# Router logits with the weights stationary: 512 token columns through two 64-column tiles

## What was changed

The router's weights (128 features x 36 logits) become the stationary operand, and the 512 token columns of the half are streamed. Of the four feature slices of a block, the even ones write rows 0 to 35 of a bank and the odd ones rows 64 to 99, which are two 64-column tiles of the array. VectorE gathers both row ranges over the blocks in `by_expert` (128 x 512, its unused rows set to zero). At the end of the half four products, with `by_expert` stationary and `twice` (two stacked identities of 36 columns) streamed, add the two ranges and give a row for each token. VectorE's scaling by 1/rms reads that product from its bank, and stands after `second_norm(2)` instead of before it.

```diff
-        acc = sb("acc", [P, TT, G + E])
+        twice = sb("twice", [P, G + E])
...
+        by_expert = zv[:, (TT + 1) * BANK:(TT + 2) * BANK]
+        logit_rows = [slice(g, g + G + E) for g in (0, 64)]
...
+        r_zero, r_tok = sem("r_zero"), sem("r_tok")
...
+            do.then(tt(twice[:, :], ident[:, 0:G + E], ident[:, 64:64 + G + E], ALU.add))
...
                 def add_logits(n):
                     dve.wait_ge(r_lg, h * 4 + n + 1)
-                    part_ = ps[:, 4 if n % 2 == 0 else 0, 0:TT * (G + E)].rearrange("p (t n) -> p t n", t=TT)
                     if n == 0:
-                        ins = nc.vector.tensor_copy(acc[:, :, :], part_)
+                        dve.wait_ge(r_zero, 2 * h + 2)
                     else:
                         dve.wait_ge(r_acc, h * 4 + n + FREE_BANK)
-                        ins = tt(acc[:, :, :], acc[:, :, :], part_, ALU.add)
+                    for rows in logit_rows:
+                        part_ = ps[rows, 4 if n % 2 == 0 else 0, :]
+                        if n == 0:
+                            ins = nc.vector.tensor_copy(by_expert[rows, :], part_)
+                        else:
+                            ins = tt(by_expert[rows, :], by_expert[rows, :], part_, ALU.add)
                     ins.then_inc(r_acc, 1)
+
+                for rows in (slice(32, 64), slice(96, 128)):
+                    nc.vector.memset(by_expert[rows, :], 0.0).then_inc(r_zero, 1)
...
                 second_norm(1)
                 add_logits(3)
-                dve.wait_ge(r_acc, h * 4 + 4 + FREE_BANK)
-                do(tt(lg_all[:, bass.ds(before, TT), :], acc[:, :, :],
-                      rstd[:, 4:8].unsqueeze(2).to_broadcast([P, TT, G + E]), ALU.mult))
 
                 dve.wait_ge(x1_free, h + 1 + FREE_ROWS)
                 second_norm(2)
+                dve.wait_ge(r_tok, h + 1)
+                do(tt(lg_all[:, bass.ds(before, TT), :],
+                      ps[:, 1, 0:TT * (G + E)].rearrange("p (t n) -> p t n", t=TT),
+                      rstd[:, 4:8].unsqueeze(2).to_broadcast([P, TT, G + E]), ALU.mult))
                 second_norm(3)
...
                 def logits(n):
                     pe.wait_ge(r_cols, h * 16 + 4 * n + 4)
+                    x_cols = zv[:, 0:TT * BANK].rearrange("p (t a s) -> p a t s", t=TT, a=4)
+                    for a in range(4):
+                        last = mm(ps[logit_rows[a % 2], 4 if n % 2 == 0 else 0, :]
+                                  .rearrange("p (t s) -> p t s", t=TT),
+                                  rw[:, 4 * n + a, :], x_cols[:, a, :, :], start=a < 2, stop=a >= 2)
+                    last.then_inc(r_lg, 1)
+
+                def logits_by_token():
+                    pe.wait_ge(r_acc, h * 4 + 4 + FREE_BANK)
                     for t in range(TT):
-                        for a in range(4):
-                            last = mm(ps[:, 4 if n % 2 == 0 else 0, t * (G + E):(t + 1) * (G + E)],
-                                      tgrp[t][:, a * P:(a + 1) * P], rw[:, 4 * n + a, :],
-                                      start=a == 0, stop=a == 3)
-                    last.then_inc(r_lg, 1)
+                        last = mm(ps[:, 1, t * (G + E):(t + 1) * (G + E)], by_expert[:, t * P:(t + 1) * P],
+                                  twice[:, :], start=True, stop=True)
+                    last.then_inc(r_tok, 1)
...
                 columns(3)
                 logits(3)
+                logits_by_token()
```

## The computation

```python
D_MODEL, SEQ, N_GROUPS, E_PER_GROUP, N_EXPERTS, TOP_K = 2048, 1024, 4, 8, 32, 2

x = x + concat(pool(..), sgu(..), conv(..)) @ w_out      # x: 1024 x 2048, float32
h2 = rms_norm(x, norm_ffn)
x = x + hier_moe(h2, ...)                                # then a final rms_norm

def hier_moe(h, rg_w, rg_b, re_w, re_b, w1, w3, w2):
    lg = hf @ rg_w + rg_b                # 1024 x 4: the group, top 1 of a softmax
    le = hf @ re_w + re_b                # 1024 x 32: the experts, top 2 inside the group
    ...                                  # tokens sorted by expert, gated MLPs of 32 experts
```

## Baseline

| | |
|---|---|
| timed executions | 2497.53, 2497.85, 2497.96 us |
| span of the profiled execution | 2499.3 us |
| TensorE (PE) busy | 2271.8 us, 91%, 10402 matmul records |
| VectorE (DVE) busy | 1787.1 us, 72% |
| ScalarE (ACT) busy | 1330.3 us, 53% |
| chain that ended last | PE 74%, DMA 10%, DVE 6% |
| logits products (L1664) | 256 records, 35.1 us busy, mean 305 ns |

### Its profile

One profiled execution on the slowest core, in us unless ns is written; L12 is line 12 of the kernel. 1 busy time (PEld: TensorE's weight loads), 2 busy tenths in 40 slices (PEclk: granted clock), 3 DMA queues, 4 the chain that ended last, 5 costly groups with the idle time before them and its releaser, 6 DMA issues.

```text
span 2499.3 us, 32558 instructions
## 1 busy us (share of the span) xinstructions
PE 2271.8 (91%) x10402; PEld 1870.3 (75%) x10402; DVE 1787.1 (72%) x2052; ACT 1330.3 (53%) x1623; POOL 247.0 (10%) x338
## 2 busy tenths in 40 slices
PE   5999999996999999999479999999999999999950
PEld 4888878885788887888358888887778888877740
DVE  4588764224488967222768989888888988888857
ACT  4212253233222235222258888887788888887842
POOL 1000000000000000000321211112011111111100
PEclk8999999998999999999689999999999999999975
DMA  7333324315533322522899999999999999999987
GB/s 236 94 90 101 101 87 158 118 51 190 144 101 95 96 96 76 185 101 100 281 234 370 372 371 391 380 380 354 391 376 371 378 379 364 363 384 359 381 353 292
DMA packets 308900, 608.87 MB, mean 244 GB/s; under 512 B 15000, under 2 KB 130524, under 8 KB 281566
## 3 DMA queue, kind: packets, MB, share of 16 engines
q1 hardware_dynamic: 290686, 531.12, 60.9%
q0 software_dynamic: 16992, 68.51, 8.6%
q10 hardware_dynamic: 1152, 8.39, 0.8%
HBM read 569.28 MB, written 45.49 MB: 246 GB/s over the span
## 4 chain that ended last, share of the span: by engine, by line
PE 74%; DMA 10%; DVE 6%; issue 4%; ACT 3%; SPq 2%; POOL 1%; DVEq 0%; POOLq 0%; ACTq 0%
PE ps L1527 23%; PE ps L1529 23%; PE ps L1528 23%; DMA raw_more<-in_exp_w 5%; PE ps L1522 3%; SPq L418 2%; ACT w_hi L953 2%; PE ps L1664 1%; DMA raw<-in_exp_w 1%; DVE hid L1408 1%; DMA extra_d<-tab_i 1%; DMA spare_d<-ident 1%; DVE xT_lo L1399 1%; DVE w_lo L1421 1%; DMA h_d<-rows 1%
## 5 line engine op out<-in xcount | busy, mean ns | idle before, releaser
L1527 PE MATMUL ps<-w_hi,xT_hi 128*128 128x512 f32 x1024 | 407.8, 398 | 15.7 <-DVE w_lo L1421 13.9
L1529 PE MATMUL ps<-w_hi,xT_lo 128*128 128x512 f32 x1024 | 400.7, 391 | 0.0
L1528 PE MATMUL ps<-w_lo,xT_hi 128*128 128x512 f32 x1024 | 400.1, 391 | 0.0
L1033 DVE TENSOR_TENSOR w_lo<-raw,w_hi 128x1024 fp32r<-128x1024 f32 x176 | 209.1, 1221 | 241.7 <-ACT w_hi L751 241.0
L1527 PE MATMUL ps<-act_hi,w_hi 128*128 128x512 f32 x896 | 353.4, 394 | 8.4 <-DVE w_lo L1033 8.4
L1421 DVE TENSOR_TENSOR w_lo<-raw_high,w_hi 128x1024 fp32r<-128x1024 f32 x256 | 307.9, 1223 | 70.2 <-ACT w_hi L953 61.2
L1528 PE MATMUL ps<-act_lo,w_hi 128*128 128x512 f32 x896 | 350.3, 391 | 0.0
L1529 PE MATMUL ps<-act_hi,w_lo 128*128 128x512 f32 x896 | 350.2, 391 | 0.0
L751 ACT ACTIVATE w_hi<-raw 128x1024 fp32r<-128x1024 f32 x176 | 180.4, 1056 | 302.6 <-PE ps L1529 302.6
L1421 DVE TENSOR_TENSOR w_lo<-raw,w_hi 128x1024 fp32r<-128x1024 f32 x256 | 303.2, 1221 | 45.3 <-ACT w_hi L953 39.2
L1421 DVE TENSOR_TENSOR w_lo<-raw_more,w_hi 128x1024 fp32r<-128x1024 f32 x256 | 307.4, 1221 | 36.5 <-ACT w_hi L953 28.1
(11 more groups left out here) (271 smaller groups left out, 3150.1 us busy)
## 6 DMA issues: line engine op xcount, KB each, us to landing
raw<-in_exp_w SPq DMA_DIRECT2D x128, 1024.0 KB, 18.2
raw_more<-in_exp_w SPq DMA_DIRECT2D x128, 1024.0 KB, 16.8
raw_high<-in_exp_w SPq DMA_DIRECT2D x128, 1024.0 KB, 20.5
raw<-in_w_in SPq DMA_DIRECT2D x56, 1024.0 KB, 5.5
raw<-in_w_out SPq DMA_DIRECT2D x32, 1024.0 KB, 5.1
x_in<-in_x SPq DMA_DIRECT2D x8, 1024.0 KB, 12.5
mid<-in_x POOLq DMA_DIRECT2D x2, 4096.0 KB, 14.6
x_d<-mid POOLq DMA_DIRECT2D x8, 1024.0 KB, 5.3
```

The source lines that it names most:

```text
L1033: tt(w_lo[:, s, :], raw[:, c % RAW, j * UNIT:(j + 1) * UNIT], w_hi[:, s, :].bitcast(F32), ALU.subtract).then_inc(lo_ready, 1)
L1527: mm(out_, s_hi, m_hi, start=start, stop=False)
L1528: mm(out_, s_hi, m_lo, start=False, stop=False)
L1529: return mm(out_, s_lo, m_hi, start=False, stop=stop)
```

## A guess before measuring

The prediction took TensorE to set the pace in the out projection. From 2497.9 us it took 8 (tiles at once) and 3 (clock), added 2 (VectorE's tails): 2489 us, predicted as 2490 us, range 2484 to 2499.

## Timing with the edit

Run time stayed within half a per cent, down by 0.44%.

The changed kernel takes 2485.01 us (median of 11 runs; before, in the same comparison, 2497.53 us). The ratio of the comparison is 0.9956, 95% interval 0.9944 to 0.9967: 11 us faster, between 8 and 14 (the two medians by themselves lie 12.5 us apart). The span of its profiled execution is 2490.2 us, against 2499.3 us.

What follows compares the result with a forecast made beforehand.

Steps and rivals of the forecast that it cites:

- TensorE sets the pace in the output projection, so a shorter group comes off the span: Out projection: six logits groups, three per half, stand between TensorE's products with no wait in front; their shrinkage shortens the span.
- The two tiles run at once, likelier than not: Middle logits groups: the two 64-column tiles run at the same time, 1.3 us less each, 8 us for six; chance 0.6.
- the count of passes: Middle logits groups: with both tiles at once, in-order issue leaves about five pass lengths of eight, 2.1 us.
- The other case, serial tiles at the price of the old group: Middle logits groups: tiles run one after another, a group costs what the old one did; 2497 us in all.
- The clock: 3 of about 5 us come back: Behind three of six groups the granted clock falls, about 1.7 us each, 5 us in all; denser streaming saves 3 us.
- Each end of a half grows by 0.9 us, 2 us in all: Tails of both halves: VectorE adds two 512-column slices instead of one 144-column tile, about 0.9 us more each, 2 us back.
- The way to a slower kernel, serial tiles with a clock that falls behind all six groups: Middle groups and tails: serial tiles, 5 us of clock, 2 us more in each tail, 2505 us; chance of slower 0.04.

Runs made afterwards that it cites:

- the second trace: The changed kernel run and traced again with no edit, against the kernel before: ratio 0.9958 (0.9945 to 0.9972).

## Afterwards

### Why the prediction was right, and where it missed

The main cause of the 11 us is that the two column tiles of the array run at the same time in six groups of products that lie wholly on TensorE's path. A middle group took 3.49 us before and takes 1.94 us now, 6 x 1.55 = 9.3 us. With all four products put into one column tile the group took 3.64 us, and the stretch that holds the change (from the first half's pooling products to the first routing step, 939.2 us long) was 8.0 us longer than the changed kernel's; with the groups done twice it was 11.1 to 11.5 us longer. The second cause is the clock, about 4.8 us. What VectorE's longer ends of the halves gave back is 3.1 us in one trace and 3.8 us in another.

- **TensorE sets the pace in the output projection, so a shorter group comes off the span.** Right. With the six groups done twice, each took 3.65 us instead of 1.94, 10.3 us in all, and the stretch was 11.1 to 11.5 us longer.
- **The two tiles run at once, likelier than not.** Right, and more so than predicted. The step that failed in size was the count of passes: in-order issue was to leave five pass lengths of eight, 2.1 us for a group and 8 us for six. The records start in pairs, the group is four pass lengths of 0.43 us plus 0.2 us, and the term measured 9.3 us. The other case, serial tiles at the price of the old group, was nearly right as a price: 3.64 us in one tile. The Trainium skill, "TensorEngine Tiling (Array Packing)", section "Key Properties", says that different tiles can execute their weight loads and products in parallel, and that changing the tiling mode drains the engine. This case agrees with the first: 3.64 us on one tile, 1.94 us on two, a factor of 1.88. For the second, there is a gap of 0.09 us at the head of the groups, with one tile and with two; no run here separates it from other causes.
- **The clock: 3 of about 5 us come back.** The mechanism was right, the term too small. Behind three of the six old groups the products were 0.43 us apart instead of 0.23 us (1.2 instead of 2.4 GHz), seven, five and seven of them. The first block from group to group took 50.5 us with such a fall and the second 48.9 us without, so a fall costs 1.6 us; the middle one costs as much (27.2 us from the third group to the first add, 25.6 us in the second half without it), as it also slowed the group's last passes. After the change none is left, in two traces: 4.8 us. It is how the small products stand, not how long they take: dense 512-column products in one tile, 3.64 us a group, left the full clock in all six blocks, and so did the old 36-column products cut into four pieces. Those two kernels were 3.2 and 3.6 us shorter in the stretch than the kernel before. The Trainium skill, "TensorE: Matmul & The Clock Gate", Part 1, describes a clock that is low by default and that activity releases. The trace agrees in so far as the clock came back each time while 128x512 products ran without a gap.
- **Each end of a half grows by 0.9 us, 2 us in all.** Too small, and this is the step whose mechanism missed: it counted VectorE's added work and put at nothing what the moved wait does to the next half. The extra adds were as forecast (1.38 us instead of 0.30), and at the end of the second half the growth was 0.7 us (18.0 to 18.7 us). At the turn of the halves it was 2.4 and 3.1 us (45.0 to 47.3 and 48.1 us from the first add to the next half's first product). The restoring products do hide behind the norm's third row tile, as predicted. But VectorE's scaling, with its wait for them, now stands between the last two row tiles. From the scaling to VectorE's first step of the next half pass 5.9 and 6.3 us in two traces of the changed kernel (6.7 us with one column tile), and only one row tile of 2.3 us is left to cover them, so VectorE idles 3.3 to 3.8 us. With the scaling moved behind the last row tile the way took 6.0 us, the step came 1.9 to 2.4 us later and the idle time was 5.7 us; with it moved ahead of both row tiles the way took 6.4 us and the idle time was 1.5 us. That the step follows the scaling is shown; what fills the 6 us, the way round the loop in the sequencer or the fetch of its instructions, is not. Before the change that step came 5.1 us behind the scaling, and 4.5 us behind VectorE's last wait for another engine (0.27 us, for GpSimd), with no idle time. So 6 us is no fixed price of the loop. The DMA engines differ too: nearly all are busy in the idle stretch of the changed kernel, and they were 36% busy over 597.0 to 599.9 us in the kernel before. What part they have was not tested, and this step stays open.
- **The sum.** 9.3 + 4.8 - 3.1 = 11.0 us, against 11.2 us measured in the stretch, and 10.3 against 10.8 us in the second trace. What is left, 0.2 and 0.5 us, fits the clock granted over the first 7.8 us from the next half's first product: 0.61 before, 0.64 and 0.68 after, which is no part of the forecast. The forecast was 8 + 3 - 2 = 9 us, rounded to 2490 us. Two terms were too small on the gain's side and one on the loss's, and 2485 us lies near the low end of the range of 2484 to 2499 us. The way to a slower kernel, serial tiles with a clock that falls behind all six groups, did not occur; even the form with one column tile kept its clock, and gave a ratio of 0.9989 (0.9976 to 1.0002).

### What to carry to other kernels

Where few output columns are wanted, make the narrow matrix stationary, stream 512 columns and alternate between two 64-column tiles: here that brought a group from 3.49 to 1.94 us, from its start to the next product's, while the same products in one tile gained nothing (3.64 us). Count also what stands behind a cluster of small products: look at the spacing of the big products after it, and if the clock falls, spread the cluster or make it dense. And when a wait moves towards the end of a loop body, look at the engine's first step of the next turn, not only at the work that was added.

### What the runs showed that was not expected

- The program issues the four products one after another and each leaves two passes, yet with two column tiles the passes started in pairs: 1.85 us for eight passes of 0.43 us. In one tile the same passes started one by one.
- Three and a half microseconds of 36-column products lowered the granted clock in three blocks of six; the same products in four pieces of 0.8 us, or dense ones of 3.64 us, did so in none.
- VectorE took 5.9 to 6.7 us from its scaling, near the end of the loop body, to its first instruction of the next turn. No row of the profile names what it waits for, only "issue", and it grew visible when the work behind the scaling shrank from 4.6 to 2.3 us. Before the change the same way took 5.1 us and held no idle time.
